# Two reorderings and a second PSUM bank in a large transformer kernel: the scan's z gate, its weight sums, and the hybrid attention's value products

## What was changed

There are three edits. In the scan, ACT takes z tile 0 out through the SiLU before the two small exponentials instead of after them. In the scan's loop, DVE does all three stages of the weight sums after group b (j = 1, 3, 5), and none after group c (j = 2, 4, 6). In the hybrid, the pairs' value products go into `outp[1]` and `outp[0]` in turn, the first of a pair waits for the copy of the pair before last (`places=2`), and ahead of the output projection's first part PE waits for the seventh pair's copy, since that part uses `outp[1]`.

```diff
 def attend_pe(..., scores_first=lambda t: False, places=1):
...
-    after(pe, head_taken, head0 + outs * (at // per))
+    after(pe, head_taken, head0 + outs * max(0, at // per - places + 1))
...
 def pair_units(p):
...
-    out.append(outp[0][r, q])
+    out.append(outp[(p + 1) % 2][r, q])
...
 # hybrid, pe, fill(t)
     if t == alone + 4:
         c.banks(0, 1, 4, 3)
+        e.wait_ge(head_taken, c["mixed"] + 7)
         take_summed(e, c)
...
-    scores_first=lambda t: t >= alone)
+    scores_first=lambda t: t >= alone, places=2)
...
 # hybrid, act
-    [[(outp[0][:, :], A[:, 8 + p, :])] for p in range(8)],
+    [[(outp[(p + 1) % 2][:, :], A[:, 8 + p, :])] for p in range(8)],
...
 # ssd, act
     c.add("silu", 12)
+    skip_jobs(c, 4)
+    first_z_act(e, c, 0)
     e.wait_ge(forget_ready, 4)
     e.activation(m_dec, m_dec, ACT.Exp).then_inc(ssd_exp, 1)
     e.activation(m_tot, m_tot, ACT.Exp).then_inc(ssd_exp, 1)
-    skip_jobs(c, 4)
-    first_z_act(e, c, 0)
...
 # ssd, dve
     for zg in z_groups(j):
         product_step_dve(e, c, zg, ahead=False)
-        for stage in {"b": (1, 2), "c": (3,)}.get(zg, ()):
-            weight_sums(e, c, stage)
+        if zg == "b":
+            weight_sums_now(e, c)
```

More of the change, by code:

```diff
@@ L1740, in attend_pe @@
         def attend_pe(pe, c, kind, pairs, fill, start=lambda p: None, values=None, outs=2,
-                      scores_first=lambda t: False):
+                      scores_first=lambda t: False, places=1):
             (units, order), pair0, head0 = in_order(pairs), c.n["pair"], c.n["head"]
```

## What the kernel has to compute

```python
# hybrid mixer: 16 heads of width 64, here 8 pairs
p = softmax(logits)
out = einsum('bhqs,bshd->bqhd', p, v)        # the value products

# second block, the scan ("SSD"), 16 heads in 4 chunks of 128 tokens
dt = softplus(dt_raw + dt_bias); a_cs = cumsum(dt * A)      # within a chunk
decay = exp(a_cs[-1] - a_cs); chunk_decay = exp(a_cs[-1])   # the small exponentials
states = einsum(B, decay, x * dt)            # one state per chunk and head
y = y_diag + y_off + d_skip * x
y = y * silu(z)                              # the gate; z = u @ w_z, 8 tiles of 128 columns
y = rmsnorm of each of 2 groups of 512 columns
```

## The kernel as it stood

| what | before |
|---|---|
| three runs, median (range) | 3429.93 us (3427.95 to 3430.48) |
| the profiled execution | 3429.09 us |
| its span, first to last instruction | 3427.3 us |
| mean granted TensorE clock in it | 0.997 |
| busy: PE / DVE / ACT / POOL | 99% / 65% / 18% / 1% |
| hybrid, steps of the attention | 514 to 751 us of the span |
| scan, from z tile 0 to the last step of j | 2777 to 2878 us of the span |

### Its profile

One profiled execution on the slowest core, in us unless ns is written; L12 is line 12 of the kernel. 1 busy time (PEld: TensorE's weight loads), 2 busy tenths in 40 slices (PEclk: granted clock), 3 DMA queues, 4 the chain that ended last, 5 costly groups with the idle time before them and its releaser, 6 DMA issues.

```text
span 3427.3 us, 40929 instructions
## 1 busy us (share of the span) xinstructions
PE 3379.0 (99%) x16342; PEld 2816.2 (82%) x16342; DVE 2221.7 (65%) x4433; ACT 601.1 (18%) x1296; POOL 49.7 (1%) x56
## 2 busy tenths in 40 slices
PE   8999999999999999999999999999999999999999
PEld 6888877768888888888578888877678868888888
DVE  7776859768767777665356544553346578687754
ACT  2000023231000010001331000023411234011100
POOL 0000000000000000000000000010000000000000
PEclk9999999999999999999999999999999999999999
DMA  7433512213434444332112222222122212222222
GB/s 266 154 132 140 184 66 97 84 39 131 151 124 156 151 162 154 106 124 84 52 50 86 87 86 80 91 89 82 58 80 83 84 54 70 86 86 86 87 80 80
DMA packets 63221, 355.21 MB, mean 104 GB/s; under 512 B 6276, under 2 KB 17156, under 8 KB 33156
## 3 DMA queue, kind: packets, MB, share of 16 engines
q1 hardware_dynamic: 63031, 352.60, 29.4%
HBM read 350.31 MB, written 9.34 MB: 105 GB/s over the span
## 4 chain that ended last, share of the span: by engine, by line
PE 86%; DVE 9%; issue 2%; DMA 2%; ACT 1%; SPq 0%; DVEq 0%; ACTq 0%
PE lin L432 33%; PE turn L432 31%; PE lin L539 4%; PE lin L371 4%; PE score L1759 2%; PE turn L371 2%; PE out L432 1%; PE out L1788 1%; PE lin L536 1%; DMA normed_T<-in_ada 1%; PE turn L1773 1%; DVE work L1090 1%; DVE work L3330 1%; PE lin L467 1%; PE lin L482 1%
## 5 line engine op out<-in xcount | busy, mean ns | idle before, releaser
L432 PE MATMUL lin<-normed_sums,weight_ring 128*128 128x256 f32 x2936 | 686.3, 379 | 0.2 <-DVE normed_sums L639 0.2
L432 PEld LDWEIGHTS lin<-normed_sums,weight_ring 128*128 128x128 f32 x2936 | 557.0, 190 | 75.9 <-DVE normed_sums L639 0.6
L432 PE MATMUL turn<-normed_sums,weight_ring 128*128 128x256 f32 x2048 | 482.4, 379 | 0.4 <-DVE small L3349 0.4
L432 PEld LDWEIGHTS turn<-normed_sums,weight_ring 128*128 128x128 f32 x2048 | 388.3, 190 | 53.4 <-DVE small L3349 0.8
L432 PE MATMUL turn<-normed_T,weight_ring 128*128 128x256 f32 x1712 | 391.0, 379 | 0.0
L432 PE MATMUL turn<-arena,weight_ring 128*128 128x256 f32 x1652 | 374.8, 379 | 0.5 <-DVE weight_ring L603 0.4
L432 PE MATMUL lin<-arena,weight_ring 128*128 128x256 f32 x1574 | 363.0, 380 | 2.0 <-DVE weight_ring L603 1.4
L432 PEld LDWEIGHTS turn<-normed_T,weight_ring 128*128 128x128 f32 x1712 | 324.7, 190 | 43.9
L432 PEld LDWEIGHTS turn<-arena,weight_ring 128*128 128x128 f32 x1652 | 313.2, 190 | 43.5 <-DVE weight_ring L603 1.3
L432 PEld LDWEIGHTS lin<-arena,weight_ring 128*128 128x128 f32 x1574 | 297.7, 190 | 43.9 <-DVE weight_ring L603 2.2
L432 PE MATMUL lin<-normed_T,weight_ring 128*128 128x256 f32 x1336 | 310.3, 379 | 0.0
(11 more groups left out here) (377 smaller groups left out, 3738.3 us busy)
## 6 DMA issues: line engine op xcount, KB each, us to landing
weight_ring<-in_up SPq DMA_DIRECT2D x110, 1024.0 KB, 4.8
arena<-in_ada SPq DMA_DIRECT2D x54, 768.0 KB, 4.5
weight_ring<-in_down SPq DMA_DIRECT2D x40, 1024.0 KB, 4.9
normed_T<-in_ada SPq DMA_DIRECT2D x36, 768.0 KB, 4.9
weight_ring<-in_down SPq DMA_DIRECT2D x20, 768.0 KB, 4.3
weight_ring<-in_dil_qk SPq DMA_DIRECT2D x9, 1024.0 KB, 4.9
weight_ring<-in_hyb_qk SPq DMA_DIRECT2D x8, 1024.0 KB, 4.8
weight_ring<-in_xbc SPq DMA_DIRECT2D x6, 1024.0 KB, 4.8
```

Of the source, the lines that this page charges most:

```text
L432: last = pe.matmul(o[:, at + n * H:at + (n + 1) * H], weight_block(slot, pairs, block, kp), op(kind, kp0 + kp), start=opens and g != "f" a ...
```

## Timing with the edit

The kernel needs nearly the same time, 0.19% more.

Eighteen runs of the changed kernel had a median of 3436.22 us (3433.25 to 3439.99), eighteen of the kernel before 3429.79 (3426.64 to 3433.3). The ratio is 1.0019, with a 95% interval of 1.0013 to 1.0026: 6.4 us slower. The profiled execution's span is 3434.4 us, against 3427.3.

What follows compares the result with a forecast made beforehand. TensorE bounds the kernel, busy 3379.0 of 3427.3 us. Terms 1.2 + 0.7 + 0.7 + 0.6 - 0.2 gave 3.0 us more, a median of 3432.9 us; range 3429 to 3437, the forecast's own 3431 to 3435.

Steps and rivals of the forecast that it cites:

- rival 3: Scan, z tile 1: 6.9 us at half clock cost 3.4 us, giving 3436.3, chance 0.12; a longer stretch, 3437.9, chance 0.05.
- The exponentials: Scan, z tile 0: SiLU first makes the exponentials end later, so DVE and all that follows start 1.2 us later.
- The weight sums: Scan's loop: stage 3 ahead of line 580 frees the bank later, 0.7, 0.7 and 0.6 us at j = 3, 5, 7.
- the slack of 0.14 us at j = 7: Scan's loop: line 580 ended 0.14 us before PE's start, so the delay at j = 7 was put at 0.6 us.
- the third term: Scan's loop, j = 7: PE's delay from the moved weight sums, put at 0.6 us.
- The second bank: Hybrid's value products: three waits of at most 0.8 us go, but later waits take most back; 0.2 us won.
- the three later waits: Hybrid, pairs 2, 6 and 7: PE's waits for DVE of 1.51, 2.69 and 1.20 us, which follow the removed waits.
- The chain at pair 2: Hybrid: DVE's chain up to line 584 starts earlier and moves by 0.26 us, and so does PE.
- The clock: Behind PE's long waits the granted clock falls to half; the sum counted nothing for it.
- costs nothing: Scan: before the change, the lower clock ends inside the state products, which DVE outpaces, at no cost.
- the 7.8 us: PE's work at the lower clock, costing 3.9 us, from which the loss would pass 0.2%.

Runs made afterwards that it cites:

- e3_sums: Only the weight sums' third stage moved to the odd steps, on the kernel before: 3431.84 us, ratio 1.0007.
- e9_late24: Kernel before with SiLU first, DVE's four scalings ahead of its exponentials wait, weight sums after group d at j = 2 and 4 alone: 3426.99 us.
- e1_bank: Only the hybrid's second bank for the value products, on the kernel before: 3429.76 us, ratio 1.0000.
- e5_scaled_first: Kernel before with z tile 0's SiLU first and DVE's wait for the exponentials moved behind its four scalings: 3430.28 us, ratio 0.9999.

## Review

### Why the prediction was right, and where it fell short

The measured 3436.22 lies in the range of 3429 to 3437, near its upper end, and within 0.2%. It lies outside the forecast's own range of 3431 to 3435, and next to the 3436.3 of rival 3, which had 0.12; that number is met by luck, since it was made of one stretch of 6.9 us at z tile 1, and the profile has other ones. The expected loss was 3.0 us, and 6.4 came (4.5 to 8.9 by the interval of the ratio). By the terms of the sum:

- **The exponentials**, 1.2 us: 1.15 in the table. The SiLU began 0.04 us behind z tile 0, the exponentials followed its end by the table's 1.28 us, and the wait of about 3.0 us at the first state product was 3.11. The page's figure of a drain beside the load (the Trainium skill, "ScalarE: Activation LUTs", "What ACT_TABLE_LOAD costs") shows nowhere here: 1.31 us lie between the SiLU's end and the first exponential, the load and 0.03 us beside it. The same page's rule to group by table set ("Rules for kernel authors"), which this change follows, cost time here: the two loads that it saved were off the path, one ahead of z tile 0's SiLU, whose lateness was hidden, and one inside 11 us in which ScalarE waited, and the one that is left, on which DVE waits, starts 1.2 us later.
- **The weight sums**, 0.7 + 0.7 + 0.6: 0.72, 0.73, 0.72. The step as put was right, the delay isn't given back. Right, too, was that DVE waits for PE's y in turn. A misreading is the slack of 0.14 us at j = 7: PE starts 0.14 us behind the end of line 580 at j = 3 as well, where it waits for it (2825.97 and 2826.11). It is the hand-over, so nothing comes off the third term.
- **The second bank**, -0.2: in its own experiment -0.2 by the medians, where the runs can't tell 3 us, with the three later waits longer, as said. The chain at pair 2 moved by 0.21 us, counted from the first score (105.46 to 105.25).
- **The clock** was mis-sized. The sum had it at nothing, and it stood as rival 3 with 0.12 for one longer stretch, 3.4 us. The profile has three new stretches of some 3.4 us each, at pair 2, in z tile 1 and behind j = 3, and half of the one at pair 6 is gone; the two in the scan cost 3.2 us. The step that fell short is that the lower clock "costs nothing", with a fall into z tile 1 as an exception of 0.12 and 0.05. The rival looked at z tile 1 alone, and neither at pair 2 nor at the loop, although it had the waits there growing. By the mean clocks the half clock grew by some 8 us per execution, about the 7.8 us from which the prediction had the loss pass 0.2%; the loss stayed just below, at 0.19%.

What stays open is how much of the 3.4 us over the sum (3.7 by the means) is clock in an average run. In the profile it is 3.2 of 4.1 us, the runs at equal clock say some 2.5 us, and filling the waits in the scan brought 0.6 to 1.8 us. Open, too, is what decides whether the clock falls: behind the same waits it fell in some profiles and not in others.

### What to carry to other kernels

Before taking a wait away, find who paces the stretch behind it: an engine without idle time up to the next wait swallows whatever is won ahead of it, and a reordering that is hidden on one engine (a late SiLU) may feed the one that paces (DVE's wait for the exponentials). On a kernel that TensorE bounds, price a longer wait twice, once as idle time and once as a possible stretch at half clock behind it, here 1.5 to 1.7 us where it falls on work that paces. In this loop, in which two engines take turns at waiting for one another, moving work within a round did not shorten it: ahead of what the other waits for, the work lengthened it by its own time (59.5 us from j = 1 to 7 in `e3_sums`, 57.3 before), and behind that the wait came back at another place (57.5 in `e9_late24`).

### What the runs showed beside that

Whether a fall of the clock costs time depends on how far the other engine's chain is behind. Over the state products of the kernel before it cost nothing: the stage to z tile 1 is 15.29 us in its profile with the fall, and 15.25 in those of `e1_bank` and `e3_sums`, where the clock stayed full there. In `e5_scaled_first`, where DVE starts sooner after z tile 0, it made the state products slower than the DVE chain, for 1.12 us of new waiting. Runs of the kernel before with a mean clock of 0.998 and runs with 0.996 lay 5 us apart (3426.6 and 3431.6), which is more than most edits here. And `e1_bank` has three waits of 2.1 to 3.5 us in place of 1.2 to 2.7, and three of up to 0.8 us less, with no change of its time that the runs can tell.
